# Three held slots instead of two at the end of a projection, and the third weight split moved into the hand-over

**Trace summary.** One profiled execution on the slowest core, in us unless ns is written; L12 is line 12 of the kernel. 1 busy time (PEld: TensorE's weight loads), 2 busy tenths in 40 slices (PEclk: granted clock), 3 DMA queues, 4 the chain that ended last, 5 costly groups with the idle time before them and its releaser, 6 DMA issues.

```text
span 3164.5 us, 36478 instructions
## 1 busy us (share of the span) xinstructions
PE 2942.7 (93%) x14116; PEld 2405.9 (76%) x14116; DVE 2061.0 (65%) x2692; ACT 1471.2 (46%) x2117; POOL 168.8 (5%) x162
## 2 busy tenths in 40 slices
PE   2999989878999999999899999998999999888999
PEld 1887878747888888888885787887578788876787
DVE  6778785686788797765536555544655554598654
ACT  3444453465454454545535544444354444344543
POOL 0000000000000000000400000000000000393000
PEclk9999999989999999999999999998599999889999
DMA  7767673204677687965530355554045455430453
GB/s 265 253 225 278 227 239 140 80 1 160 246 245 256 208 300 244 319 199 186 220 133 1 139 184 196 178 191 164 23 164 185 170 202 194 148 109 25 153 186 133
DMA packets 101548, 566.97 MB, mean 179 GB/s; under 512 B 20480, under 2 KB 20992, under 8 KB 44672
## 3 DMA queue, kind: packets, MB, share of 16 engines
q1 hardware_dynamic: 101376, 564.63, 51.2%
HBM read 563.50 MB, written 1.09 MB: 178 GB/s over the span
## 4 chain that ended last, share of the span: by engine, by line
PE 75%; DVE 11%; ACT 5%; DMA 5%; issue 3%; SPq 0%; DVEq 0%; ACTq 0%
PE banks L349 21%; PE banks L351 21%; PE banks L350 21%; DVE w_rest L336 2%; PE banks L1093 2%; PE banks L1116 2%; DVE ada_terms L383 2%; ACT w_high L326 2%; PE banks L712 2%; PE banks L1101 1%; DMA ada_tiles<-in_w_ada 1%; DVE od_glu L1710 1%; DMA w_raw<-in_w_ffn_out 1%; DVE od_xbc L1751 1%; PE banks L587 1%
## 5 line engine op out<-in xcount | busy, mean ns | idle before, releaser
L336 DVE TENSOR_TENSOR w_rest<-w_raw,w_high 128x2048 fp32r<-128x2048 f32 x426 | 978.6, 2299 | 568.2 <-ACT w_high L326 567.9
L326 ACT ACTIVATE w_high<-w_raw 128x2048 fp32r<-128x2048 f32 x426 | 811.1, 1907 | 257.4 <-PE banks L351 211.1
L349 PE MATMUL banks<-w_high,u_parts 128*128 128x512 f32 (+1 forms) x2160 | 828.2, 383 | 23.2 <-DVE post_term L490 13.8
L351 PE MATMUL banks<-w_high,u_parts 128*128 128x512 f32 (+1 forms) x2160 | 816.7, 378 | 0.0
L350 PE MATMUL banks<-w_rest,u_parts 128*128 128x512 f32 (+1 forms) x2160 | 815.3, 377 | 0.0
L349 PEld LDWEIGHTS banks<-w_high,u_parts 128*128 128x128 f32 x2160 | 410.6, 190 | 96.2 <-issue 26.1
L351 PEld LDWEIGHTS banks<-w_high,u_parts 128*128 128x128 f32 x2160 | 410.3, 190 | 76.0
L350 PEld LDWEIGHTS banks<-w_rest,u_parts 128*128 128x128 f32 x2160 | 411.1, 190 | 70.7
L349 PE MATMUL banks<-w_high,gated_high 128*128 128x512 f32 x968 | 379.3, 392 | 5.5 <-DVE w_rest L336 3.9
L351 PE MATMUL banks<-w_high,gated_rest 128*128 128x512 f32 x968 | 376.9, 389 | 0.0
L350 PE MATMUL banks<-w_rest,gated_high 128*128 128x512 f32 x968 | 376.8, 389 | 0.0
(11 more groups left out here) (233 smaller groups left out, 3020.2 us busy)
## 6 DMA issues: line engine op xcount, KB each, us to landing
w_raw<-in_w_ffn_in SPq DMA_DIRECT2D x242, 1024.0 KB, 5.0
w_raw<-in_w_ffn_out SPq DMA_DIRECT2D x121, 1024.0 KB, 5.0
ada_tiles<-in_w_ada SPq DMA_DIRECT2D x152, 512.0 KB, 5.1
w_raw<-in_w_mix SPq DMA_DIRECT2D x54, 1024.0 KB, 5.0
w_raw<-in_w_mix_out SPq DMA_DIRECT2D x22, 1024.0 KB, 4.9
post_gain_row<-post_mod SPq DMA_DIRECT2D x10, 512.0 KB, 6.1
na_bias<-in_na_bias SPq DMA_DIRECT2D x1, 4096.0 KB, 14.1
pre_gain_row<-in_gain SPq DMA_DIRECT2D x6, 512.0 KB, 8.5
```

The source lines that it names most:

```text
L326: act.activation(w_high(g)[:, 0:n], raw[:, g % RING, 0:n], ACT.Copy).then_inc(w_hi_ready, 1)
L336: nc.vector.tensor_tensor(w_rest(g)[:, 0:n], raw[:, g % RING, 0:n], w_high(g)[:, 0:n].bitcast(F32), ALU.subtract).then_inc(w_lo_ready, 1)
L349: nc.tensor.matmul(ps, hi_a, hi_b, start=first_, stop=False)
L351: return nc.tensor.matmul(ps, lo_a, hi_b, start=False, stop=last_)
```

**Starting point.**

| | before |
|---|---|
| median of the runs | 3166.03 us |
| profiled execution | 3166.3 us, span 3164.5 us |
| TensorE (PE) busy | 2942.7 us, 93% of the span |
| VectorE (DVE) busy | 2061.0 us, 65% |
| ScalarE (ACT) busy | 1471.2 us, 46% |
| shares of the chain that ended last | PE 75%, DVE 11%, ACT 5%, DMA 5%, issue 3% |

**Computes.**

```python
def swiglu(h, w_gate, w_up, w_down):
    return (jax.nn.silu(h @ w_gate) * (h @ w_up)) @ w_down

def second_block(x, norm_w, ...):
    for l in range(DEPTH):
        nw = norm_w[l]
        x = x + 0.5 * rms_norm(swiglu(rms_norm(x, nw[0]), ...), nw[1])
        hn = rms_norm(x, nw[2])
        m = even_mixer(hn, ...) if l % 2 == 0 else odd_mixer(hn, ...)
        x = x + rms_norm(m, nw[3])
        x = x + 0.5 * rms_norm(swiglu(rms_norm(x, nw[4]), ...), nw[5])
    return x
```

**Modification.**

`HOLD` becomes a pair: two held slots up to sublayer 3, three from sublayer 4 on. `split_upto` lets a projection from sublayer 4 on split only the two lead slots of the next sublayer ahead of the hand-over, not three. The third is split inside the hand-over: on ScalarE between its part of tile 0 and the squares of tile 1, on VectorE between its part of tile 0 and the post-norm of tile 1. ScalarE's part of tile 0 also moves ahead of the first square of tile 1.

```diff
-HOLD = 2
+HOLD = 2, 3
...
             if s >= 4:
-                g = min(g + (j >= n - 3) + (j >= n - 2), first[name] + n + 2)
+                g = min(g + (j >= n - 3), first[name] + n + 1)
...
-            for j in range(n - HOLD):
+            hold = HOLD[s >= 4]
+            for j in range(n - hold):
                 slot(j, 0)
                 slot(j, 1)
...
             for tt in range(2):
-                for j in range(n - HOLD, n):
+                for j in range(n - hold, n):
                     slot(j, tt)
...
             stat_act(s, 0, 0)
+            part_act(s, 0, 0)
+            highs(begins[s] + 2)
             post_square(s - 1, 0, 1, 0)
-            part_act(s, 0, 0)
             post_square(s - 1, 0, 1, 1)
...
             part_dve(s, 0, 0)
+            rests(begins[s] + 2)
             post_scale(s - 1, 0, 1, 0, 2)
```

**Effect.** The edit hardly moved the run time (-0.46%).

The changed kernel takes 3151.45 us, the median of six runs (3149.22 to 3156.31), beside 3165.97 us for six runs of the kernel before: 14.5 us less, ratio 0.9954 with a 95% interval of 0.9942 to 0.9966. The traced execution took 3150.67 us.

The account below looks back on a forecast made before the run. TensorE was taken as the bound around the change. Five feed-forward hand-overs gaining 0.9 us each, less two mixers losing 0.5 each, gave 3.5 us less: 3162.5 us, range 3156 to 3168.

Parts of the forecast that it names:

- The wait for tile 0 vanishes: At the hand-overs, VectorE's chain starts some 4.5 us earlier, more than TensorE's 2.72 us idle at sublayer 11.
- the two terms named for it: At sublayer 11: projection tile 0 complete about 2.75 us earlier, and the 2.29 us third split no longer before VectorE's chain.
- Most of it comes back on tile 1: At hand-overs, tile 1's normalised first half comes 11.7 us behind tile 0's transpose; TensorE came at 9.7, so 2.0 lost.
- Split weights late in every projection: Last slot's split weights, needed 2.75 us earlier, come late: 1.5 us on each of eight projections, 3175 us; slower chance 0.08.
- Net idle time: TensorE gains about 1 us at each of five feed-forward hand-overs, loses about 0.5 us at mixers 7 and 10.
- the sum: Over all seven hand-overs: 5 x 0.9 - 2 x 0.5 = 3.5 us less.

**Why the prediction was wrong.**

The forecast was 3162.5 us, no change beyond 0.2%; measured were 3151.45 us, 14.5 us below the kernel before.

**The main cause.** Of the 14.5 us, 9.1 are shown to be the change: from the first slot that it touches to the end, two traces of the kernel before took 1410.1 us each and two of the changed kernel 1401.0 and 1401.2. They come in the main from VectorE no longer splitting the next sublayer's third weight slot (2.29 us) when tile 0 of the projection is complete. With that split moved alone, and two slots held as before, the same stretch took 1404.0 us (6.1 less), by one trace; the kernel took 3159.31 us, 6.1 less than before, with an interval of 2.8 to 9.8. The third held slot adds 3.0 us on top, and only together with the move: alone it made the kernel 11.4 us slower, 3176.88 us, because the third slot's buffer then comes free later and VectorE waits for it. The change also moves ScalarE's part of tile 0 ahead of the first square of tile 1. That was not run by itself; TensorE's wait for this part was 4.8 us in six waits both before and after.

**The wait for tile 0 vanishes: held.** It was some 3 us at each of the seven hand-overs and is 0. At sublayer 11 VectorE's chain for tile 0 starts 4.0 us earlier, measured from the end of the projection, where 4.5 was forecast (the two terms named for it, 2.75 and 2.29 us, add up to 5.0).

**Most of it comes back on tile 1: held, in its place and nearly in its size.** Tile 1's transposes begin 11.4 us behind tile 0's, where 11.7 was forecast. With the split moved, on ScalarE and VectorE, into the idle time ahead of their part of tile 0, that distance fell to 9.67 us at sublayer 6, both waits were gone and the kernel took 3131.86 us. So the split in front of tile 1 is what the change gave back.

**Split weights late in every projection, the feared path to slower: not seen.** TensorE waited 16.0 us for split weights instead of 13.4, but 2.2 us of the difference lie in mixer 10 and 0.4 us behind the hand-over into sublayer 5, none at a held slot.

**Net idle time: undersized.** A feed-forward hand-over was to gain 0.9 us (worked out as about 1, summed as 0.9); into sublayer 6 its idle time fell from 3.32 to 2.06 us (64.13 us less 60.81 busy, and 63.11 less 61.05), 1.26 us, and at the four others by 0.5 to 1.5 us. The two mixers were to lose 0.5 us each, because tile 1 was said to be waited for already. That was so at sublayer 10 alone, which waits 10.4 instead of 10.1 us. At sublayer 7 the kernel before had no wait for tile 1: 3.13 us for tile 0 became 1.14 us for tile 1. Neither mixer's hand-over is longer (55.5 against 55.8 us, 58.7 against 58.8). In all, idle time at the hand-overs fell by 5.8 us (44.4 to 38.6) where the sum had 3.5.

**The step that failed: the sum counted idle time at the hand-overs alone.** It put everything else at nothing, TensorE's clock above all. But of the 15.7 us between the first two traces 12.4 are the same products done in less time (2942.7 and 2930.3 us busy). The forecast gain was 3.5 us, the measured one 14.5. Of the 11.0 us between them, by the first traces, 2.3 are idle time at the hand-overs that was sized too small, 1.9 are products that ran faster there, 1.4 lie between the hand-overs, and 5.4 ahead of the change. Without these last the kernel would have taken about 3156.9 us, inside the forecast range.

That a wait costs more than its length is shown. Right behind a wait of 2.98 us the granted clock was 0.50, the 1.2 GHz level, where the products before it had run at 2.4 GHz. With the waits of the kernel before filled by products that nobody reads, and the chain as long as before, the clock stayed at 1.00 in that place and the kernel took 3150.22 us beside 3162.65, 12.4 us less. The Trainium skill's page "TensorE: Matmul & The Clock Gate" ("Part 1: The HAM clock gate") has the same rule, a clock that depends on how busy the engine has lately been; the trace agrees, with 0.50 behind the wait and 1.00 with it filled.

In the changed kernel the gain from this is partial: at sublayer 6 the wait of 1.60 us for tile 1 is still followed by a clock of 0.51. From the change on TensorE's busy time for the same products fell by 6.7 us (1324.31 to 1317.61). At the hand-overs it fell by 1.9 us (396.8 to 394.9), and by no more than 0.6 us if the second traces are compared (395.5 to 394.9), so that part is hardly clear of noise. The other 4.8 us are nearly all in mixer 10, where the mean clock rose from 0.89 to 0.92. There idle time rose by 3.4 us, with 2.2 us more waiting for weight splits, so that the net gain of that mixer is 1.8 us (207.3 to 205.5). That the shorter waits ahead of mixer 10 bring this about is not shown: it took 207.2 us with the split moved alone, and 205.0 us with the third held slot alone, whose waits are longer.

**What stays open.** The other 5.4 us of the measured difference lie where both kernels run the same instructions. This stretch took 1754.4 and 1754.3 us in the two traces of the kernel before, 1747.8 and 1746.6 in those of the changed one, and 1749.0, 1751.3, 1753.5 and 1751.8 in four other kernels that share it. The 1753.5 belong to a kernel with both parts of the change, so nothing in the runs ties this stretch to either part. It goes with the clock: in the three shortest of these traces the clock stood at half for 51 to 58 us of the stretch, in the five others for 65 to 75. It repeats within 1.2 us in the two programs that were traced twice, but the executions of one program differ too, along with their mean clock: the ten with the split moved alone go from 3153.62 us at a mean clock of 0.968 to 3168.71 us at 0.962. Whether something of the program as a whole sets where the clock falls, or chance, was not settled. A forecast from the hand-overs could not have held it.

**What to carry to other kernels.**

Ask of every piece of work that stands ahead of a critical chain whether it could run in the chain's own waiting time on the same engine: with three held slots, one split of 2.29 us at the head of the chain (where it also waited for its buffer) gave 3176.88 us, between the two tiles 3151.45, and in the gap in which VectorE waits for TensorE 3131.86. When waits of TensorE are counted, look also at the granted clock in the microseconds behind each: where it falls to half, as behind most of these waits, the same products take longer. When two kernels share their first part, compare the traces there too: here 6 to 8 us of the difference between the traces lay ahead of the first instruction that was changed. An order that completes something earlier pays only if the engine that takes it up is free by then.

**What the runs showed of the hardware.**

Twelve unread products in front of each of seven waits made the kernel 12.4 us faster: from the first held slot on it took 1398.5 instead of 1410.1 us although the products stand for 84 x 0.23 = 19 us of work (0.23 us is the spacing of such products in the trace). At the hand-over into sublayer 6 the mean clock rose from 0.97 to 1.00.

A wait's length alone does not tell whether the clock falls. In the changed kernel it fell to half behind a wait of 1.60 us at sublayer 6 (0.51 over the 3.40 us behind it) and stayed full behind one of 1.63 us at sublayer 11. In the two traces of the kernel before it fell behind a wait of 3.05 us at sublayer 9 and stayed full behind one of 3.11 us in the same place.
